# One weight buffer loaded earlier and filled twice, the token gather in plain float32 between the halves of the down product, and the expert biases in the last pair

### What is the reference?

```python
def expert_rows(args):
    xe, e = args
    gu = xe @ w_gate_up[e] + b_gate_up[e]          # 1024 x 2048
    g = jnp.minimum(gu[:, :D_FF], SWIGLU_LIMIT)
    u = jnp.clip(gu[:, D_FF:], -SWIGLU_LIMIT, SWIGLU_LIMIT)
    a = g * jax.nn.sigmoid(SWIGLU_ALPHA * g) * (u + 1.0)
    return a @ w_down[e] + b_down[e]               # 1024 x 1024
x = x + mixed @ w_out
h2 = rmsnorm(x, norm2_g)
x = x + moe_ffn(h2, w_router, b_router, w_gate_up, b_gate_up, w_down, b_down)
```

### Which lines change?

The sixth load goes out when the router product of the first token tile is done, ahead of the tenth load, and its buffer takes unit 14 as well, so that all later units of the first lap use the buffer of one unit earlier in the order. Tiles that lay there are moved or dropped: the split of h2 goes away, and the gather is the plain float32 product that the first pair uses already, all of it between the two halves of the down product. The biases are added in the last pair, three parts after the second and three after the third step of gate and up, and loaded early. The last down weights come in quarters.

```diff
-PIECES = (3, 3, 2, 2, 2, 2, 2, 2)
+AGAIN = 14
+SHIFT = PREFETCH + 1
+FILLS = {10: 3, 11: 3, 12: 2, 13: 2, 14: 2, 15: 2, 16: 2, 17: 2, 18: 2, 19: 2, 20: 2}
...
-        x1T = [at(f"x1T{t}", (80, 84, 124)[t], [P, KC, P]) for t in range(NT)]
-
-        sq2 = at("sq2", 88, [P, D])
-        g2row = at("g2row", 92, [P, D])
+        x1T = [at(f"x1T{t}", (80, 132, 124)[t], [P, KC, P]) for t in range(NT)]
+
+        sq2 = at("sq2", 108, [P, D])
+        g2row = at("g2row", 104, [P, D])
...
-        y_low = at("y_low", 92, [P, D], F32R)
-        h2_low = at("h2_low", 96, [P, NT, D], F32R)
-        h2_high = at("h2_high", 80, [P, NT, D], F32R)
+        y_low = at("y_low", 124, [P, D], F32R)
...
-        bdn = at("bdn", 132, [E, D])
-        gateT = at("gateT", 92, [E, TOK])
+        bdn = at("bdn", 80, [E, D])
+        gateT = at("gateT", 84, [E, TOK])
...
-            return HOMES[k] if first and k < PREFETCH else (k - PREFETCH) % DEPTH
+            if not first or k > AGAIN:
+                return (k - SHIFT) % DEPTH
+            if k == AGAIN:
+                return DEPTH + 1
...
             load(7, 0, True)
             sp.wait_ge(res_done, NT)
             load(8, 0, True)
+            sp.wait_ge(parts_done, 1)
+            load(5, 0, True)
             sp.wait_ge(res_done, 2 * NT)
             load(9, 0, True)
-            sp.wait_ge(route_done, 2)
-            sp.wait_ge(sumsq_done, 2 * NT)
-            sp.wait_ge(gained, 1)
-            load(5, 0, True)
             sp.wait_ge(route_done, NT)
             sp.wait_ge(bgu_turned, 1)
             load(4, 0, True)
...
             sp.wait_ge(unit_used, 2)
             for k in (PREFETCH, PREFETCH + 1):
                 load_part(k, 0, True, 1, slot_in[place(k, True)])
-            for k, begun in ((12, 3), (14, 5), (16, 6)):
+            for ks, begun, used in (((12, 13), 3, 4), ((14,), 4, 6), ((15, 16), 5, 8), ((17, 18), 6, 10), ((19, 20), 7, 12)):
                 for part in range(2):
                     if part == 0:
                         sp.wait_ge(part_used, begun)
                     else:
-                        sp.wait_ge(unit_used, 4 if k == 12 else k - 6)
-                    for a in range(2):
-                        load_part(k + a, 0, True, part, slot_in[place(k + a, True)])
-            for k in range(PREFETCH + DEPTH, LOADS):
-                sp.wait_ge(unit_used, k - DEPTH + 1)
+                        sp.wait_ge(unit_used, used)
+                    for k in ks:
+                        load_part(k, 0, True, part, slot_in[place(k, True)])
+            for k, used in ((21, 14), (22, 14), (23, 16)):
+                sp.wait_ge(unit_used, used)
                 load(k, 0, True)
             sp.wait_ge(route_ready, 1)
...
                 else:
-                    for part in range(2):
+                    parts = 4 if k == LOADS - 1 else 2
+                    for part in range(parts):
                         for a in range(2):
-                            load_part(k - 1 + a, PAIRS_E // 2 - 1, False, part, last_in[last_of(k - 1 + a, part)])
+                            load_part(k - 1 + a, PAIRS_E // 2 - 1, False, part, last_in[last_of(k - 1 + a, part)], SCOL // parts)
...
 
-            def turn(it, lap, b, final, opening=False, closing=False):
+            def turn(it, lap, b, final, closing=False):
 
                 def nth(per, add):
 
                     return it * (2 * per) + (2 * per * lap + b * per + add)
 
-                if opening:
-                    act.wait_ge(unit_used, 6)
-                    act.wait_ge(h2_ready, NT)
-                    for t in range(NT):
-                        A.activation(h2_high[:, t, :], h2[:, t, :], ACT.Copy).then_inc(high_ready, 1)
                 if closing:
-                    act.wait_ge(y_part, nth(6, 0))
-                    act.dma_start(bdn[:], I["b_down"][0]).then_inc(bdn_in, 16)
                     act.wait_ge(gt_turned, 1)
                     A.activation(gateT[:, :], bank[4][0:E, 0:TOK], ACT.Copy).then_inc(gatet_ready, 1)
...
-                turn(0, 0, b, False, b == 0)
+                turn(0, 0, b, False)
+            act.wait_ge(unit_used, 16)
+            act.dma_start(bdn[:], I["b_down"][0]).then_inc(bdn_in, 16)
...
-                if closing:
+                if final:
                     for q in range(6):
                         t, h = divmod(q, 2)
                         dve.wait_ge(bias_part, q + 1)
                         add_rows(t, h, 4 + q % 4, bias_added)
-                if opening:
-                    for t in range(NT):
-                        dve.wait_ge(high_ready, t + 1)
-                        V.tensor_tensor(h2_low[:, t, :], h2[:, t, :], h2_high[:, t, :], ALU.subtract).then_inc(split_ready, 1)
...
             def gather(half):
 
                 for c in range(4):
-                    cols = slice((4 * half + c) * P, (4 * half + c + 1) * P)
-                    for t in range(NT):
-                        rows = pick[:, t, :, :].rearrange("p a s -> p (a s)").bitcast(F32R)
-                        T.matmul(bank[6 + half][:, c * P:(c + 1) * P], h2_high[:, t, cols], rows, start=(t == 0), stop=False)
-                        last = T.matmul(bank[6 + half][:, c * P:(c + 1) * P], h2_low[:, t, cols], rows, start=False, stop=(t == NT - 1))
+                    last = gather_part(6, half, c, 0, NT)
                 last.then_inc(gathered, 1)
...
-            def add_biases():
-
-                pe.wait_ge(bdn_in, 16)
-                pe.wait_ge(gatet_ready, 1)
-                for q in range(6):
+            def add_biases(q0, q1):
+
+                if q0 == 0:
+                    pe.wait_ge(bdn_in, 16)
+                    pe.wait_ge(gatet_ready, 1)
+                for q in range(q0, q1):
...
                     if j == 1 and closing:
                         pe.wait_ge(y_added, nth(6, 0))
                         turn_gates()
-                    if j == 2 and closing:
-                        add_biases()
+                    if j == 1 and final:
+                        pe.wait_ge(y_added, nth(6, 0))
+                        add_biases(0, 3)
+                    if j == 2 and final:
+                        add_biases(3, 6)
                 pe.wait_ge(gu_copied_v, nth(1, 1))
                 turn_back(2)
                 pe.wait_ge(gu_done, nth(4, 4))
                 pe.sem_inc(unit_used, 2)
                 if not final:
                     pe.wait_ge(pick_ready, nth(1, 2))
-                    if opening:
-                        pe.wait_ge(split_ready, NT)
-                    if closing:
-                        pe.wait_ge(bias_added, 6)
-                    elif not opening:
+                    if not opening:
                         pe.wait_ge(y_added, nth(6, 0))
-                    gather(0)
                 pe.wait_ge(gu_copied_a, nth(3, 2))
                 turn_back(1)
                 pe.wait_ge(gu_copied_a, nth(3, 3))
                 turn_back(3)
-                if not final:
-                    gather(1)
...
-                        if split and c % 2 == 0:
+                        if split and h == 1:
+                            pe.wait_ge(last_in[last_of(k, c)], 32)
+                        elif split and c % 2 == 0:
                             pe.wait_ge(last_in[last_of(k, c // 2)], 32)
...
-                        if opening and h == 0 and c == 1:
+                        if opening and c == 1:
...
                         last.then_inc(back_turned, 1)
+                        if not final:
+                            gather(0)
+                            gather(1)
                 if not final:
                     pe.wait_ge(down_done, nth(2, 2))
...
```

More of the change, by code:

```diff
@@ L298, in build @@
         g2_in = sem("g2_in")
-        last_in = [sem(f"last_in{q}") for q in range(6)]
+        last_in = [sem(f"last_in{q}") for q in range(8)]
         part_used = sem("part_used")
@@ L302, in build @@
         most_ready = sem("most_ready")
-        high_ready, split_ready, low_ready = sem("high_ready"), sem("split_ready"), sem("low_ready")
+        low_ready = sem("low_ready")
         gained = sem("gained")
@@ L329, in place @@
         def place(k, first):
-            return HOMES[k] if first and k < PREFETCH else (k - PREFETCH) % DEPTH
+            if not first or k > AGAIN:
+                return (k - SHIFT) % DEPTH
+            if k == AGAIN:
+                return DEPTH + 1
+            return HOMES[k] if k < PREFETCH else k - PREFETCH
         def arrivals(k, lap, it):
             q = place(k, lap == 0)
+            early = [m for m in range(LOADS) if place(m, True) == q and (lap > 0 or m <= k)]
+            landed = sum(FILLS.get(m, 1) for m in early)
             if lap == 0:
[L337 to L341, removed]
+                return 16 * landed
+            later = [m for m in range(k + 1) if place(m, False) == q]
+            return (it * 3 + landed + len(later)) * 16
         def last_of(k, part):
@@ L880, in _ @@
```

(10 more changed lines are left out.)

### What does the profiler show before the change?

The page is one execution under the profiler, slowest core; times in us unless marked ns, Lnnn a source line. Parts: engine busy times, 40 slices in busy tenths (PEclk is TensorE's granted clock), DMA queues, the critical chain, the costliest instruction groups (busy, mean ns, idle before and its releaser), DMA issues.

```text
span 1254.3 us, 14315 instructions
## 1 busy us (share of the span) xinstructions
PE 1194.1 (95%) x5748; PEld 561.5 (45%) x5748; DVE 368.9 (29%) x675; ACT 175.8 (14%) x348; POOL 43.2 (3%) x45
## 2 busy tenths in 40 slices
PE   9999999999999999999998989898989999999997
PEld 5454556444553444434343434344443434343433
DVE  0396231131432323322222313132322222222314
ACT  3213323001320101101010101010010101010101
POOL 2040320000000000000000000000000000000000
PEclk9999999999999999999999999999999999999899
DMA  8563535239799999999999999999999999999996
GB/s 295 115 173 125 118 110 202 84 142 402 282 377 411 428 427 427 427 428 428 428 427 428 429 429 427 427 428 430 427 427 427 430 428 427 427 429 419 427 422 254
DMA packets 51023, 445.35 MB, mean 355 GB/s; under 512 B 5731, under 2 KB 7539, under 8 KB 24878
## 3 DMA queue, kind: packets, MB, share of 16 engines
q1 hardware_dynamic: 47582, 438.45, 84.1%
q0 software_dynamic: 2208, 5.08, 2.4%
q10 hardware_dynamic: 1200, 1.35, 0.4%
HBM read 439.63 MB, written 5.22 MB: 355 GB/s over the span
## 4 chain that ended last, share of the span: by engine, by line
PE 75%; DMA 23%; DVE 1%; issue 1%; SPq 0%; ACT 0%; DVEq 0%; PEldq 0%; ACTq 0%
DMA near<-in_w_gate_up 22%; PE bank L1791 20%; PE bank L1848 18%; PE bank L1337 14%; PE bank L1601 3%; PE bank L1554 3%; PE bank L1714 3%; PE bank L1713 3%; PE bank L1767 3%; PE bank L1759 1%; PE bank L1859 1%; PE bank L1760 1%; PE bank L1737 1%; DMA g<-in_norm_g 0%; SPq L459 0%
## 5 line engine op out<-in xcount | busy, mean ns | idle before, releaser
L1791 PE MATMUL bank<-near,xT 128*64 128x512 f32 x1296 | 358.1, 604 | 20.2 <-DMA near<-in_w_gate_up 10.4
L1791 PE MATMUL bank<-ring,xT 128*64 128x512 f32 x736 | 231.3, 616 | 26.6 <-DMA near<-in_w_gate_up 13.8
L1791 PEld LDWEIGHTS bank<-near,xT 128*64 128x64 f32 x1296 | 116.6, 139 | 158.6 <-issue 157.6
L1337 PE MATMUL bank<-ring,hT 128*128 128x512 f32 (+1 forms) x432 | 181.6, 577 | 0.4 <-DVE hT L900 0.4
L1848 PE MATMUL bank<-near,aT 128*64 128x512 f32 x640 | 170.0, 595 | 1.8 <-DVE aT L1271 1.8
L1791 PEld LDWEIGHTS bank<-ring,xT 128*64 128x64 f32 x736 | 74.5, 141 | 169.2 <-issue 168.2
L1337 PEld LDWEIGHTS bank<-ring,hT 128*128 128x128 f32 x432 | 80.7, 190 | 90.5 <-issue 85.5
L1848 PE MATMUL bank<-ring,aT 128*64 128x512 f32 x384 | 113.3, 595 | 0.0
L854 ACT ACTIVATE gu<-bank 128x512 f32<-128x512 f32 x48 | 28.7, 597 | 501.0 <-PE bank L1791 501.0
L1191 DVE TENSOR_TENSOR x<-x,bank 128x512 f32<-128x512 f32 x102 | 62.9, 682 | 120.2 <-PE bank L1760 104.7
L1254 DVE COPY gu<-bank 128x512 f32<-128x512 f32 x16 | 11.1, 692 | 280.2 <-PE bank L1791 280.2
(11 more groups left out here) (282 smaller groups left out, 816.6 us busy)
## 6 DMA issues: line engine op xcount, KB each, us to landing
near<-in_w_gate_up SPq DMA_DIRECT2D x76, 2048.0 KB, 26.2
ring<-in_w_gate_up SPq DMA_DIRECT2D x43, 2048.0 KB, 24.3
near<-in_w_down SPq DMA_DIRECT2D x35, 2048.0 KB, 26.5
ring<-in_w_down SPq DMA_DIRECT2D x23, 2048.0 KB, 25.9
ring<-in_w_in SPq DMA_DIRECT2D x16, 1024.0 KB, 9.3
near<-in_w_gate_up SPq DMA_DIRECT2D x10, 1024.0 KB, 13.9
near<-in_w_down SPq DMA_DIRECT2D x8, 1024.0 KB, 22.1
ring<-in_w_gate_up SPq DMA_DIRECT2D x6, 1024.0 KB, 7.0
```

Of the source, the lines that this page charges most:

```text
L1337: last = T.matmul(z_bank(k, t)[:, 0:w], hT[:, c, t * P:(t + 1) * P], ring[:, (u + c // 4) % RING, (c % 4) * w:(c % 4 + 1) * w], start=(c = ...
L1791: last = T.matmul(bank[n][64 * a:64 * a + 64, :], xT[:, w, 64 * a:64 * a + 64], slot_of(k + a, first)[:, 2 * FF * r + 512 * n:2 * FF * r + ...
```

### How fast was the old version?

| | before |
|---|---|
| profiled execution, its time / its span | 1256.46 us / 1254.3 us |
| TensorE busy, share of the span | 95% |
| bytes moved, mean over the span | 445.35 MB, 355 GB/s |
| rate in most slices of the expert part | 427 to 430 GB/s |
| mean granted TensorE clock | 0.989 of full speed |
| third pair to fourth, by the first piece of gate and up on the chain | 437.25 to 490.76 us |

### What was predicted before the run?

The weight stream was taken to bound the kernel from the fifth pair on. A kept lead of 1.7 us less 0.6 at the end gave 1.1 us less, up to 5; taking 1.8, it forecast 1254.8 us, range 1250.0 to 1258.0.

### Faster or slower?

Change in run time: +0.22%.

The kernel after takes 1260.19 us (median of 20 runs, 1256.34 to 1264.55) against 1257.24 us before (20 runs, 1254.58 to 1258.72): ratio 1.0022, 95% interval 1.0014 to 1.0029. It is slower by 2.95 us, where 1.8 us less was forecast. The profiled execution took 1258.34 us, its span 1256.1 us, so the trace shows one of the quicker runs: 1.8 us of the 2.95.

What follows compares the result with a forecast made beforehand.

Steps and rivals of the forecast that it cites:

- the lead of the weight stream: Early sixth load and twice-filled buffer let the stream run 4.9 us ahead; stalls behind longer early pairs leave 1.7 us.
- The stream sets the pace in the late pairs.: From the fifth pair on, weights take 58.8 us a pair at 428 GB/s, against about 53.5 us for TensorE.
- The plain gather costs as much as the split one.: On TensorE the plain gather takes about 5.4 us, 48 records near 0.11 us, like the split one.
- The new place makes each pair 1.9 us longer.: Between the down product's halves nothing waits, so the gather lengthens each pair by 5.4 - 3.5 = 1.9 us.
- On the other side about 1260 us: Slower case, chance 0.16: longer pairs (1.9 us) and clock dips use up TensorE's slack, binding late pairs; about 1260 us.
- The biases nearly cancel: Last two pairs: 4.7 us saved, 1.7 from a slow-clock stretch gone, less 5.1 for biases and 1.9: 0.6 us against.
- The quarters at the end gain nothing.: Last down weights loaded in quarters: no gain, because TensorE is behind the weight stream there.

### Why was the prediction wrong?

The main cause of the measured 2.95 us is the place of the token gather. In the old place some 3.5 us of its 5.4 stood in TensorE's waits while the other engines made the gated rows; between the halves of the down product it fills none. With the gather alone put back, the changed kernel stood 0.4 us above the kernel before instead of 2.95 (1257.23 us, ratio 1.0007, 0.9998 to 1.0016). With the gather alone moved in the kernel before, that went from 1256.86 to 1263.71 us. With both moves, of the gather and of the biases, taken back in the changed kernel, it was 2.4 us faster than before (1254.44 us, ratio 0.9979, 0.9971 to 0.9988). From there the move of the gather costs 8.0 us (1262.41), and the move of the biases on top of it takes 2.6 off: together, but for rounding, the 2.95.

The step of the prediction that failed is the lead of the weight stream.

- **The stream sets the pace in the late pairs.** Right: their weights arrive every 58.8 us before and 58.7 after. But in the changed kernel this begins only in the seventh pair, at 666 us, where it began in the fifth, at 545 us. In the six pairs up to there TensorE sets the pace, and a longer pair counts in full.
- **The early load and the buffer filled twice move the stream ahead by 4.9 us, and the longer pairs take most of that back; 1.7 us were to be kept.** This step failed, and first in the 4.9. Without the two other moves the arrivals come forward by 1.9 us only (687.79 against 689.67 us). The stream is 1.9 MB ahead at 330 us, but then waits for free buffers more than before (393 GB/s for 428 from 420 to 450 us), and 0.8 MB of the lead is left at 450 us. The longer pairs then took 2.7 us (690.46 against 687.79), about the 3.2 that were allowed for it. So all of the lead is lost: the load of a late pair's last gate and up weights goes out at 666.03 us instead of 661.10, and the weights arrive 0.7 to 0.8 us later than before. That is 2.5 us against the term.
- **The plain gather costs as much as the split one.** Right: 5.36 us for 48 instructions, where about 5.4 was said.
- **The new place makes each pair 1.9 us longer.** Right in its size: 29.7 us of waits in 16 pairs, 1.86 us each, new in 15 of them. What the step left out of the sum is the clock. Behind that wait the granted clock fell to 0.50, the 1.2 GHz level, in five of the 16 pairs of the trace, and the half of the down product took 8.78 us instead of 7.09. Only one of the five lies where TensorE sets the pace. With the wait mostly filled by work that is thrown away, and pairs otherwise as long, no half was slow, the weights of the late pairs arrived 1.4 us sooner (in one trace of each, counted from the start of the first pair of experts, which by chance differs by up to 2 us between traces), and the time was 1258.21 us, 1.5 us less by the distances from before (intervals 1.0003 to 1.0021 and 1.0014 to 1.0029).
- **On the other side about 1260 us, if the longer pairs and clock dips together use up TensorE's slack, so that the late pairs are bound by it.** The number came, the reason did not, as far as the trace shows: the late pairs still wait for their weights at the pace of the stream. That it came out at 1260.19 is luck.
- **The biases nearly cancel: out of the pair before the last, into the last.** Near: from the arrival of the weights of the last pair but one to the last down matmul it was 1245.4 - 1160.0 = 85.4 us before (1160.0 is the arrival of the pair ahead, 1101.21, plus one pitch) and 1247.3 - 1160.7 = 86.6 us after, 1.1 us more, where 0.6 was said. The biases are not the cause: put back alone in the changed kernel they made it slower still, 1262.41 us. But the two moves hang together. With the gather in its old place, the biases in the last pair cost 2.8 us (1254.44 to 1257.23 us). There TensorE has slack in the pair before, which hides part of them (it was 3.4 us late for the weights, with 5.3 us of biases). With the gather moved that slack is gone (6.6 us late).
- **The quarters at the end gain nothing.** Not tried by itself. In the last pair TensorE was not waiting for weights in the trace.

The prediction's sum was 1.1 us less; it took 1.8, between that and 5, without a row for it. The sum in the trace: arrivals 0.7 later, 1.1 more from there to the last matmul, 1.8 us, the difference of the spans. The remaining 1.1 us of the medians lies between the profiled run and the middle one; the two longest runs of the changed kernel have a mean granted clock of 0.984 and 0.986, the profiled one 0.990, which fits more slow halves, but no trace of those runs was read. That the wait costs, and not work between the halves, was tested: with half the gather (2.7 us) ahead of the down product and half between, the wait was gone and the kernel took 1255.30 us, 1.5 us less than before. What stays open is why that is 1.8 us better than the whole gather in its old place. Counted from the start of the first pair the weights arrive 1.8 us sooner (687.60 - 333.19 against 689.42 - 333.25 us), and from 420 to 450 us the stream moves 416 GB/s against 395; this fits buffers of the first down half that are freed sooner, but was not tested by itself.

On the clock, the Trainium skill ("TensorE: Matmul & The Clock Gate", Part 1) says that TensorE runs at 1.2 or 2.4 GHz, and that a gate sets this by how busy it has been. The trace agrees with the two levels: 0.50 and 1.00 in the windows behind the wait.

### What carries over to other kernels?

Work that seems to be only in the way may be what fills a wait; before moving it, find the same stretch without it (here the last pair, which has no gather) and see which wait comes out. Then leave just enough in place to fill the wait, here half of the work, and move the rest. Two moves that lean on the same slack have no price of their own: the biases in the last pair cost 2.8 us with the gather in its old place, and with it in the new one the time was 2.6 us less with them there. And a load that goes out earlier is worth only what the buffers behind it can keep: of 1.9 MB brought forward by 330 us, 0.8 MB was left at 450 us.

### What did the runs show of the hardware?

Behind a wait of 1.9 us between stretches of dense matmuls the granted clock fell to half in five of 16 pairs, each time at 1.7 us of extra time for the 32 products behind it, and in the other eleven it did not. In two other kernels with the same wait it fell in six (the gather alone moved) and nine (the biases put back) of the 16. With some 1.3 us of matmuls in the wait it fell behind none. In the pair at 476 us the fall came after TensorE had begun again: the first product behind the wait was still at its full pace (0.64 us), the third took 1.06 us.
